# Expert retrieval: diagonal order on VectorE, key scores in pieces, and two gathers moved into the output projection

### What does this kernel compute?

```python
def _peer(u, wq, sub_keys, up, down):
    def block(ub):
        q = (ub @ wq).reshape(tb, PEER_HEADS, 2, PEER_DKEY // 2)
        s1 = jnp.einsum('thd,hnd->thn', q[:, :, 0], sub_keys[:, 0])
        s2 = jnp.einsum('thd,hnd->thn', q[:, :, 1], sub_keys[:, 1])
        t1, i1 = lax.top_k(s1, PEER_TOPK)
        t2, i2 = lax.top_k(s2, PEER_TOPK)
        cand = (t1[..., :, None] + t2[..., None, :]).reshape(tb, PEER_HEADS, PEER_TOPK * PEER_TOPK)
        ...
        top, pos = lax.top_k(cand, PEER_TOPK)
        eidx = jnp.take_along_axis(cidx, pos, -1).reshape(tb, PEER_HEADS * PEER_TOPK)
        g = jax.nn.softmax(top.astype(jnp.float32), axis=-1).reshape(tb, -1).astype(ub.dtype)
        act = jax.nn.gelu(jnp.einsum('td,tkd->tk', ub, up[eidx]))
        return jnp.einsum('tk,tkd->td', g * act, down[eidx])
    ...

x = _layer_norm(DEEPNORM_ALPHA * x + g1 * yx, ln1_w[l], ln1_b[l])
fx = _peer(x * (1.0 + sc2) + sh2, peer_wq[l], peer_keys[l], peer_up[l], peer_down[l])
x = _layer_norm(DEEPNORM_ALPHA * x + g2 * fx, ln2_w[l], ln2_b[l])
```

### Which lines change?

In the loop, VectorE makes the diagonal of slots 0 to 9 right behind the three routing steps of that same slot; slot 10's comes with slot 11, and so on to the end as before. There are four diagonal buffers for two. The eight products of a unit's key scores are issued one at a time ahead of slots 5 to 12. (Units of the first tile of a layer, which also fold the key weights, keep their block.) At the head of the stage, the projection's transposed input `mixT` is laid out by tile, and the ring's first three buffers lie over it, so that a buffer can be gathered as soon as its tiles are projected; the dots of slots 0 and 1 are taken before the last tile's residual and norm.

```diff
-KEY_AT = 8
+KEY_AT = 5
+DIAGS = 4
+DIAG_OWN = 10
+EARLY = 2
...
-        mixT = r(KD, T)
+        mixT = r(NT, KD, P)
-        diag = r(2, P)
+        diag = r(DIAGS, P)
-        ring = [Region(wo_at + n * 2 * D)(2 * D) for n in range(WO_SLOTS)] + [Region(mixer_top + n * 2 * D)(2 * D) for n in range(MIX_SLOTS)] + [last_slot]
+        ring = ([Region(mixer_top + n * 2 * D)(2 * D) for n in range(MIX_SLOTS)] + [Region(wo_at + n * 2 * D)(2 * D) for n in range(WO_SLOTS)]
+                + [last_slot])
...
# TensorE
+                def key_score(h, bank, k):
+                    mm = e.matmul(bank[:, 0:2 * NKEY], uTs[:, k, :], wk_heads[:, bass.ds(h, 1), :, k, :].rearrange("p a f n -> p (a f) n"),
+                                  start=(k == 0), stop=(k == KD - 1), skip_group_check=True)
+                    if k == KD - 1:
+                        mm.then_inc(sem("L.key_mm"), 1)
...
                     for k in range(TOPK):
                         if k == TURN_AT and turn is not None:
                             turn_u(turn)
-                        if k == KEY_AT and key_head is not None:
-                            key_scores(un + LEAD + 1, key_head, ps[2], un + LEAD + 2)
+                        if key_head is not None and KEY_AT <= k < KEY_AT + KD:
+                            if k == KEY_AT:
+                                e.wait_ge(sem("L.route_read"), un + LEAD + 2)
+                                e.sem_inc(sem("pe_token"), 1)
+                            key_score(key_head, ps[2], k - KEY_AT)
                         weigh(un * TOPK, k)
# GpSimd
-                    if k == 0:
+                    if k < MIX_SLOTS:
+                        turned = min(2 * (k + 1) - t0, nt)
+                        if turned > 0:
+                            e.wait_ge(sem("L.y_ready"), turned)
+                    if k == MIX_SLOTS:
                         e.wait_ge(sem("L.y_ready"), nt)
# VectorE
                     def make_diag(un, k, slot):
                         e.wait_ge(sem("L.act_done"), un * UN + (k + 1))
-                        if not (isinstance(un, int) and un * UN + k <= 1):
-                            e.wait_ge(sem("L.slot_done"), un * UN + (k - 1))
-                        e.tensor_scalar(diag[:, k % 2, :], ...)
+                        if not (isinstance(un, int) and un * UN + k < DIAGS):
+                            e.wait_ge(sem("L.slot_done"), un * UN + (k + 1 - DIAGS))
+                        e.tensor_scalar(diag[:, k % DIAGS, :], ...)
+
+                    def early_dots():
+                        lc.restart()
+                        lc.link(e.tensor_copy(u, u_next))
+                        for k in range(EARLY):
+                            e.wait_ge(sem(f"rows{k}"), 32 * u_before + 16)
+                            e.tensor_tensor_reduce(ring[k].bitcast(BF16)[:, 0:D], ring[k][:, 0:D], u, 1.0, 0.0, ALU.mult, ALU.add, dots[:, k:k + 1]).then_inc(sem("L.dot_done"), 1)
...
                         for k in range(TOPK):
-                            e.wait_ge(sem(f"rows{k % RING}"), ...)
-                            e.tensor_tensor_reduce(prod[:, k % 2, :], ring[k % RING][:, 0:D], u, ...)
-                            if k >= 1:
+                            if not (first and k < EARLY):
+                                e.wait_ge(sem(f"rows{k % RING}"), ...)
+                                e.tensor_tensor_reduce(prod[:, k % 2, :], ring[k % RING][:, 0:D], u, ...)
+                            if k > DIAG_OWN:
                                 make_diag(un, k - 1, own_slot)
                             if k % RING == RING - 1:
                                 stage_index(next_slot, k // RING)
                             for _ in range(3):
                                 next(steps, None)
                             if k in more_at:
                                 next(more_steps, None)
+                            if k < DIAG_OWN:
+                                make_diag(un, k, own_slot)
...
-                    for m in range(4, nt):
+                    for m in range(4, nt - 1):
                         residual_norm(m)
+                    if q_ctx:
+                        early_dots()
+                        residual_read(nt - 1)
+                    else:
+                        residual_read(nt - 1)
+                        early_dots()
+                    residual_rest(nt - 1)
                     e.sem_inc(sem("L.ln1_done"), 1)
```

More of the change, by code:

```diff
@@ L781, in out_half @@
                     for k in range(KD):
-                        mm = e.matmul(ps[2 * (m % 2) + hf][:], mixT[:, k, (t0 + m) * P:(t0 + m + 1) * P], wo[:, k, hf * 512:(hf + 1) * 512],
+                        mm = e.matmul(ps[2 * (m % 2) + hf][:], mixT[:, t0 + m, k, :], wo[:, k, hf * 512:(hf + 1) * 512],
                                       start=(k == 0), stop=(k == KD - 1))
@@ L805, in turn_u, with key_scores @@
                     mm.then_inc(sem("L.uT_mm"), 1)
-                def key_scores(unit, h, bank, reads):
-                    if reads is not None:
-                        e.wait_ge(sem("L.route_read"), reads)
+                def key_score(h, bank, k):
[3 more added lines that the diff above has]
+                        mm.then_inc(sem("L.key_mm"), 1)
+                def key_scores(h, bank):
                     for k in range(KD):
-                        mm = e.matmul(bank[:, 0:2 * NKEY], uTs[:, k, :], wk_heads[:, bass.ds(h, 1), :, k, :].rearrange("p a f n -> p (a f) n"),
-                                      start=(k == 0), stop=(k == KD - 1))
-                    mm.then_inc(sem("L.key_mm"), 1)
+                        key_score(h, bank, k)
                 def first_scores(h):
@@ L821, in first_scores @@
                         e.wait_ge(sem("L.y_read"), nt)
-                    key_scores(h, h, ps[4 + h] if h < LEAD else ps[2], None)
+                    key_scores(h, ps[4 + h] if h < LEAD else ps[2])
                 for x in range(2 * nt):
@@ L839, in weigh @@
                     for hf in range(2):
-                        mm = e.matmul(ps[hf][:], diag[:, k % 2, :], ring[k % RING][:, D + hf * 512:D + (hf + 1) * 512],
+                        mm = e.matmul(ps[hf][:], diag[:, k % DIAGS, :], ring[k % RING][:, D + hf * 512:D + (hf + 1) * 512],
                                       start=False, stop=False, skip_group_check=True)
@@ L862, in folding_unit @@
                             e.wait_ge(sem("L.wk_evac"), 4 * (h + LEAD + 2))
-                            key_scores(h + LEAD + 1, h + LEAD + 1, ps[2], h + LEAD + 2)
+                            e.wait_ge(sem("L.route_read"), h + LEAD + 2)
+                            key_scores(h + LEAD + 1, ps[2])
                         weigh(h * TOPK, k)
@@ L1044, in _ @@
                         bank = ps[4 + items.index(("tile", k)) % 2]
-                        e.activation(mixT[:, 0:MLH, t * P:(t + 1) * P], bank.rearrange("p (h t) -> p h t", h=MLH), ACT.Copy).then_inc(sem("L.mlT_evac"), 1)
+                        e.activation(mixT[:, t, 0:MLH, :], bank.rearrange("p (h t) -> p h t", h=MLH), ACT.Copy).then_inc(sem("L.mlT_evac"), 1)
                 meet(e, "act")
@@ L1177, in _ @@
                 meet(e, "pool")
-                nt = NT - (0 if q_ctx else NCT)
+                t0 = 0 if q_ctx else NCT
+                nt = NT - t0
                 def gather(k):
@@ L1445, in keep_values @@
                     if b < NBAND:
-                        dst = mixT[:, 4 + c, CTX:T].rearrange("p (r w) -> p r w", w=GRID_W)[:, :, b * QB:(b + 1) * QB]
-                        src = src.rearrange("p (r c) -> p r c", r=ROWS)
+                        dst = mixT[:, NCT:NT, 4 + c, :].rearrange("p t (r w) -> p t r w", w=GRID_W)[:, :, :, b * QB:(b + 1) * QB]
+                        src = src.rearrange("p (t r c) -> p t r c", t=NT - NCT, c=QB)
                     else:
-                        dst = mixT[:, 4 + c, (b - NBAND) * P:(b - NBAND + 1) * P]
+                        dst = mixT[:, b - NBAND, 4 + c, :]
                     e.tensor_copy(dst, src).then_inc(sem("L.o_att"), 1)
@@ L1463, in _, with residual_read @@
                 meet(e, "dve")
-                def residual_norm(m):
+                def residual_read(m):
                     t = t0 + m
@@ L1478, in residual_norm, with residual_rest @@
                     ins.then_inc(sem("L.y_read"), 1)
+                def residual_rest(m):
+                    t = t0 + m
+                    w = tmp[:, m % 2, :]
                     e.wait_ge(sem("L.y_read"), m + 1)
@@ L1489, in residual_norm @@
                     ch.link(e.tensor_tensor(X[:, t, :], w, ln1r[:, 1, :], ALU.add))
+                def residual_norm(m):
+                    residual_read(m)
+                    residual_rest(m)
                 if True:
                     nt = NT - t0
+                    UN = TOPK
                     u_before = 0 if l == 0 else PH * NT
-                    UN = TOPK
                     def route(un, slot, bank=2):
```

(31 more changed lines are left out.)

### What does the profiler show before the change?

How to read it: one execution, slowest core, us unless ns; L and a number is a source line. 1 busy time by engine, 2 the same in 40 slices (tenths; PEclk the granted TensorE clock), 3 DMA queues, 4 the chain that set the end, 5 groups by cost and what they waited for, 6 DMA issues and landing times.

```text
span 4487.2 us, 46141 instructions
## 1 busy us (share of the span) xinstructions
PE 3798.6 (85%) x11600; PEld 1782.4 (40%) x11600; DVE 3213.0 (72%) x8355; ACT 807.2 (18%) x2178; POOL 1512.6 (34%) x1425
## 2 busy tenths in 40 slices
PE   7998898888888888888888769989888888888886
PEld 3434654433333333333333335456443333333332
DVE  3106958788888888878888742076878888888885
ACT  2002511111111111111111121033221111111111
POOL 1110104444444444434444410011434444444442
PEclk8998999999999999999999989979999999999999
DMA  7632139999999999999999951123899999999997
GB/s 278 213 123 64 67 122 419 421 407 417 416 413 415 411 416 412 409 398 412 412 412 417 414 228 57 54 76 127 360 421 412 416 413 412 403 417 411 413 413 331
DMA packets 243604, 1486.23 MB, mean 331 GB/s; under 512 B 24960, under 2 KB 49792, under 8 KB 72688
## 3 DMA queue, kind: packets, MB, share of 16 engines
q0 software_dynamic: 191232, 1385.58, 75.4%
q1 hardware_dynamic: 52208, 98.79, 6.4%
HBM read 1477.87 MB, written 2.21 MB: 330 GB/s over the span
## 4 chain that ended last, share of the span: by engine, by line
PE 35%; DMA 26%; DVE 18%; issue 15%; POOL 3%; DVEq 1%; ACT 1%; SPq 0%; POOLq 0%; ACTq 0%; PEldq 0%
DMA arena<-in_updown,arena 25%; PE psum L840 13%; PE psum L812 6%; PE psum L643 4%; PE psum L658 3%; PE psum L782 3%; POOL arena L1181 3%; DVE arena L1571 3%; PE psum L663 2%; DVE arena L1580 2%; DVE arena L1545 1%; DVE arena L1540 1%; DVE arena L1401 1%; DVE arena L1543 1%; PE psum L692 1%
## 5 line engine op out<-in xcount | busy, mean ns | idle before, releaser
L840 PE MATMUL psum<-arena 128*128 128x512 f32 x5120 | 2429.2, 610 | 521.8 <-DVE arena L1571 518.5
L1181 POOL DMA_INDIRECT arena<-in_updown,arena x1280 | 1423.0, 1112 | 2059.1 <-PE psum L840 1680.6
L1580 DVE CUSTOM_DVE_ANT_0 arena<-arena 128x1024 bf16<-128x1024 f32 x1280 | 1567.9, 1225 | 432.6 <-DMA arena<-in_updown,arena 385.8
L840 PEld LDWEIGHTS psum<-arena 128*128 128x128 f32 x5120 | 908.1, 190 | 1961.9 <-DVE arena L1571 1179.5
L1085 ACT ACTIVATE arena<-arena 128x1 f32<-128x1 f32 x1280 | 260.4, 204 | 2685.0 <-DVE arena L1580 2679.4
L1571 DVE TENSOR_SCALAR arena<-CN,arena 128x128 f32<-128x128 f32 x1280 | 446.8, 349 | 114.7 <-PE psum L840 92.4
L812 PE MATMUL psum<-arena 128*128 (+1 forms) x1280 | 292.7, 382 | 5.6 <-DVE arena L1477 5.6
L812 PEld LDWEIGHTS psum<-arena 128*128 128x128 f32 x1280 | 245.2, 192 | 72.9 <-issue 43.1
L1175 POOL TENSOR_TENSOR arena<-arena 128x256 f32<-128x256 f32 x64 | 49.6, 809 | 597.3 <-DMA arena<-in_bias 597.3
L643 PE MATMUL psum<-arena 128*128 128x512 f32 (+1 forms) x672 | 241.2, 516 | 2.5 <-DMA arena<-in_w_in 2.5
L643 PEld LDWEIGHTS psum<-arena 128*128 128x128 f32 x672 | 128.4, 194 | 119.9 <-issue 108.1
(11 more groups left out here) (195 smaller groups left out, 2595.9 us busy)
## 6 DMA issues: line engine op xcount, KB each, us to landing
arena<-in_ada_w POOLq DMA_DIRECT2D x40, 1024.0 KB, 5.5
arena<-in_updown,arena POOLq DMA_INDIRECT x1280
arena<-in_wq SPq DMA_DIRECT2D x16, 1024.0 KB, 18.6
arena<-in_w_in SPq DMA_DIRECT2D x6, 2048.0 KB, 9.7
arena<-in_w_in SPq DMA_DIRECT2D x24, 512.0 KB, 4.1
arena<-in_ada_w SPq DMA_DIRECT2D x4, 2048.0 KB, 14.5
arena<-in_bias SPq DMA_DIRECT2D x16, 512.0 KB, 3.9
arena<-in_w_out SPq DMA_DIRECT2D x2, 4096.0 KB, 13.1
```

The lines of the kernel that those rows point to most:

```text
L840: mm = e.matmul(ps[hf][:], diag[:, k % 2, :], ring[k % RING][:, D + hf * 512:D + (hf + 1) * 512], start=False, stop=False, skip_group_chec ...
L1181: e.indirect_dma_start(ring[k % RING], None, updown, bass.IndirectOffsetOnAxis(ap=idx16[:, k:k + 1], axis=0)).then_inc(sem(f"rows{k % RING ...
L1580: e.tensor_tensor_reduce(prod[:, k % 2, :], ring[k % RING][:, 0:D], u, 1.0, 0.0, ALU.mult, ALU.add, dots[:, k:k + 1]).then_inc(sem("L.dot_ ...
```

### How long did it take before?

| | |
|---|---|
| time, median of 3 | 4485.97 us |
| the profiled execution's own time | 4488.98 us |
| its span | 4487.2 us |
| TensorE busy with matmuls | 3798.6 us (85%) |
| VectorE busy | 3213.0 us (72%) |
| GpSimd busy | 1512.6 us (34%) |
| ScalarE busy | 807.2 us (18%) |
| gathers (L1181) | 1280 |
| chain that ended last | PE 35%, DMA 26%, DVE 18%, issue 15% |

### Faster or slower?

About level: a run takes 0.31% less time than it did.

The changed kernel takes 4472.52 us (4466.4 to 4474.68, 8 runs), the kernel before 4485.79 us (4480.08 to 4488.18, 8 runs): 13.3 us less, ratio 0.9969 (95% interval 0.996 to 0.9978). The forecast was 4430 us.

The account below looks back on a forecast made before the run. The prediction took transfers to bound the kernel where the change acts. From 4486 us it subtracted 48 us for closed queue holes and 8 us for early gathers at the head, giving 4430 us, range 4405 to 4458 us.

Parts of the forecast that it names:

- about 65 us are lost to holes in the queue: Expert-stage gathers: 1,280 need 3,181 us at undisturbed pace but take 3,246 us, about 65 us lost to queue holes.
- The hole that the forecast was built on: In the loop: key scores hold TensorE 3.62 us, VectorE waits 1.22 us for a diagonal buffer, GpSimd idles 3.49 us.
- most holes should close: In the loop, earlier slot release closes most holes except at tile boundaries: three quarters of the loss, 48 us.
- VectorE behind the routing: In routing slots VectorE is already the later engine; its waits, some 0.3 us for ten slots in 80 units, might reach the queue.
- The head: two gathers per layer during the projection: Expert-stage head: two gathers during the projection take up to 2 x 2.485 us off the queue per layer; 8 us counted.
- The danger that was named: Early diagonals: VectorE waits for ScalarE's activation, some 0.3 us each; at worst about 4510 us; slower by over 0.2%: 0.04.

Follow-up runs that it names:

- the padding: The changed kernel with 64 more VectorE instructions per unit, semaphore increments that nobody waits for, behind the dots of slots 11 to 14: 4509.39 us.

### Why the forecast missed: the direction was right, the loop's gain was not there

**The main cause.** In the expert stage one of the 16 DMA engines, that is one of the sixteen chains of packets, paces the gathers: no dot starts before this engine's step, which in the changed kernel comes 4.1 us (median) behind the fifteenth. It loses about 1 us at most of the 8 KB packets that fetch VectorE's instructions, about 128 at a time: 0.33 us for the packet, and 0.97 us instead of 0.31 us for the gather packet behind it (at gather 308; 61 of 78 fetches have such a long packet behind them). The changed kernel has 80 such packets in its two expert stages, and its gathers take 77.8 us more (the excess) than the 2.485 us that each takes at undisturbed pace; 58.8 us of that come within 5 us behind a fetch, 12.8 us behind the 5.24 MB of other data that move in these stages, and 6.1 us are the rest. The kernel before has 83 packets and 83.4 us. With 64 empty VectorE instructions more in each unit there were 110 packets, an excess of 109.4 us (91.3 us behind fetches), and 4509.4 us of time, 36.9 us above the changed kernel; four long VectorE operations at the same places, 0.68 us each, which held VectorE up for longer, cost 3.8 us. The change left VectorE's instruction count almost as it was (141 per unit before, 137 after), so nearly all of the loss stayed.

**The step that failed: "about 65 us are lost to holes in the queue".** The size was near: the gathers took 83.4 us more than 2.485 us each, about 71 us without the 12.4 us that 5.24 MB of other data take. The place was wrong. GB/s and the DMA share in a stretch are means over 16 engines, and what they showed was in the main fifteen engines running dry while the one that mattered seldom did (2.48 us from one sixteenth step to the next at 404 GB/s, from 1860 to 1900 us). The trace of the kernel before had it: the sixteenth increment of a gather's semaphore comes 2.1 us (median) after the fifteenth. The hole that the forecast was built on cost nothing. GpSimd issued a gather at 1606.19 us after 3.49 us of waiting; the last increments of the gather two ahead of it and of the one behind it came at 1610.57 and 1618.00 us, 7.43 us apart, and three gathers at full pace take 7.46 us.

**The step built on it: "most holes should close", worth 48 us.** TensorE's block of key scores and the double-buffered diagonal did hold back GpSimd, and the change did release slots earlier: the lead of the fifteen engines over the late one rose from 2.1 us to 4.1 us in the median. That is where the expected gain went, into a longer wait of engines that had time. The loop part alone took 4480.5 us against 4486.0 us, about 5 us, and its excess fell by 6.0 us with 4 fetch packets fewer. The kernel with the head alone and the changed one, which differ by the loop part, show it elsewhere: behind fetches both lose as much (57.3 and 58.8 us), and the rest falls from 10.1 to 6.1 us. Holes that a better loop could close were thus worth some 10 us and not 65, and it closed 4 us of them. These are single traces; how the 5 us split between earlier release and fewer instructions is not settled.

**VectorE behind the routing.** It was named as the later engine, whose waits might reach the DMA queue. It is no limit: without the routing's work, but with its number of instructions, the kernel took 4472.95 us, as the changed kernel does; without the instructions as well, 4455.6 us.

**The head: two gathers per layer during the projection, counted as 8 us.** This held. The head alone took 4477.1 us, 8.8 us less than before. In the first layer the first gather now leaves at 629.5 us, where it left at 668 us; in the second at 3129 us, where it left at 3153 us (of which some 9 us are the first layer's gain). The changed kernel's timeline of the second layer (start, us, work, idle time ahead and what ended it):

```profile
3129.35 0.94 POOL L1193 DMA_INDIRECT arena<-in_updown,arena  x1 [81.66 <-DVE arena L1582]
3130.60 0.94 POOL L1193 DMA_INDIRECT arena<-in_updown,arena  x1 [0.31 <-issue]
3140.56 0.94 POOL L1193 DMA_INDIRECT arena<-in_updown,arena  x1 [9.01 <-PE psum L786]
```

Two go ahead, the third waits for the projection, and the gain is that of two transfers of 2.485 us in each layer, not the whole time by which the first starts earlier.

**The danger that was named,** VectorE waiting for ScalarE ahead of each early diagonal, is real but small. All waits of the diagonals for ScalarE come to 75.3 us over 1280 slots, the largest at tile boundaries (3.30 us, since ScalarE copies the tile's sum out first). The late DMA engine has work queued over that time: for the gather issued behind the longest of these waits the sixteenth increment came 2.98 us after that of the one ahead, 0.5 us more than 2.485 us.

**On the fetch itself.** The instruction packets have queues of their own, 8 and 14. The cost is not hidden here, at 0.96 us for a typical packet of queue 14 (60.6 us for 63 single steps of 0.85 to 1.1 us), since the late engine has hardly any idle time in which to hide it: its steps come 2.47 to 2.49 us apart, the time of its eight packets. At gather 308 the loss of 0.95 us is about the sum of the 0.33 us of the fetch and the 0.66 us that the gather packet behind it takes beyond 0.31 us. Why that packet takes 0.97 us, and why 17 of 78 fetches have no such packet behind them, was not tried. That queue 14 brings VectorE's instructions is shown by the padding (30 packets more there, none more on queue 8); which queues bring the other engines' code was not tried either.

### What carries over to other kernels?

Before a gain is computed from a DMA rate below its best, look at the sixteen increments of a transfer's semaphore. Here fifteen came together and one came late by a steady lead (4.8 us in the ten gathers shown), the mean rate did not show the bound (399 GB/s in a stretch with sixteenth steps at full pace), and earlier issue and more buffers won about 5 us of a hoped-for 48 us. Take off first what other transfers move in the same stretch (here 5.24 MB, 12.4 us at 422 GB/s). Count the instructions of a loop too where one DMA engine paces it: here 128 more VectorE instructions cost 0.92 us (36.9 us for 5120), over a third of a 1 MB gather. Starting the first transfers of this stage early paid their transfer time, once in each layer, as counted (8.8 us for 8 us).

### What did the runs show that I had not expected?

- Instructions without work have a price in DMA time: 5120 semaphore increments, most of them issued while a dot was running, made the kernel 36.9 us slower, 7.2 ns each.
- The late engine is not slower by itself: between fetches it takes 2.47 to 2.49 us per gather, as the others do. A steadily slower engine would have lost time in proportion to the gathers, but 60.6 us of the changed kernel's 77.8 us of excess are 63 single steps of 0.85 to 1.1 us.
- A gather took 2.485 us for 1.05 MB whether its rows were the routed ones or, with the routing left out, those of the layer's first two routings again and again: the stretches at 413 to 415 GB/s are as fast as with the routed ones.
